# First modulation rows of a two-block kernel on four column groups, first norms summed on ScalarE, context and small vectors loaded behind them

### Which function is being tuned?

```python
def rms_norm(x, g):
    xf = x.astype(jnp.float32)
    y = xf * lax.rsqrt(jnp.mean(xf * xf, axis=-1, keepdims=True) + EPS)
    return (y * g.astype(jnp.float32)).astype(x.dtype)

def ada_terms(cvec, w_mod, b_mod):
    m = jax.nn.silu(cvec) @ w_mod + b_mod                  # (1024) @ (1024, 6144)
    m = m.reshape(m.shape[:-1] + (N_MOD, D_MODEL))
    return [m[..., i, None, :] for i in range(N_MOD)]

def modulate(x, g, shift, scale):
    return rms_norm(x, g) * (1.0 + scale) + shift

# first_block
    sh1, sc1, g1, sh2, sc2, g2 = ada_terms(c, w_mod[l], b_mod[l])
    cmod = ada_terms(c_ctx, w_mod[l], b_mod[l])
    h = modulate(x, norm1_g[l], sh1, sc1)
    hc = modulate(xc, norm1_g[l], cmod[0], cmod[1])
# hybrid_mixer
    q_a, k_a, v_a, qkv_d, z_d, a_f, a_b, b_f, b_b = jnp.split(h @ w_in, offs, axis=-1)
    cq_a, ck_a, cv_a, cqkv_d, cz_d, ca_f, ca_b, cb_f, cb_b = jnp.split(hc @ w_in, offs, axis=-1)
...
```

### What was edited?

- `ada_rows`: the two conditioning vectors are repeated to 32 columns, and the eight products of a unit go in turn to four groups of 32 output partitions, two products to a group, where one group of two partitions took all eight. ScalarE copies all 128 partitions, and `ada_sum` adds the groups and turns the result at once with a constant of two columns (`pick`); it stands behind the next unit's products.
- The norms' sums of squares: ScalarE squares the token rows as loaded and sums them in the same instruction (`token_norm`); the products with ones of `norm_sum` are gone for these two norms. VectorE copies the turned tokens out of PSUM instead of ScalarE.
- The context: its load is issued behind the eight modulation units, ahead of the first unit of `w_in`; it is turned, and its norm spread, behind the first two q products.
- Tables 1 to 3 of the vectors, the gates' constants and the two narrow weights (`wab`, `wrt`) are loaded over the SyncE queue behind the context, ahead of the first unit of `w_in`, instead of over ScalarE's queue; the 1.1 MB of `con2` ahead of that of d. The tables are turned behind the context, and the SiLU of `c_2` moves behind the copies of q, k and v.

```diff
--- before.py
+++ after.py
...
@@ -71,6 +71,7 @@
     allc[:, 256:384] = row < col
     allc[:, 384:640] = np.arange(256)[None, :]
     allc[:, 640] = i % 32 == 0
+    allc[:, 641] = i % 32 == 1
 
     def rotation(hd):
 
@@ -208,7 +209,7 @@
         m1 = sb("m1", [P, 48, 2])
         m2 = sb("m2", [P, 2, 48])
         amul = sb("amul", [P, 7, 8])
-        cs = sb("cs", [P, 8, 2])
+        cs = sb("cs", [P, 8, 32])
         cs2 = sb("cs2", [P, 8])
         wab = sb("wab", [P, KT, 16])
         wrt = sb("wrt", [P, KT, NE])
@@ -272,6 +273,7 @@
         G0 = 10240
         hT = at(G0, KT, 512)
         xraw = at(G0 + 4096, 4, D)
+        arows = at(G0, 2048)
         ctxT = at(G0 + 8192, KT, T)
         vrows = at(G0 + 10240, 512)
         ybuf = at(G0 + 10240, 4, 512)
@@ -352,6 +354,7 @@
         free = [sem(f"free{b}") for b in range(8)]
         landed = [sem(f"landed{s}") for s in range(RING)]
         unit_used = sem("unit_used")
+        ctx_landed = sem("ctx_landed")
         x_landed, v0_landed, v_landed = sem("x_landed"), sem("v0_landed"), sem("v_landed")
         con_landed, con1_landed, con2_landed = sem("con_landed"), sem("con1_landed"), sem("con2_landed")
         gc_landed, wab_landed, wrt_landed = sem("gc_landed"), sem("wab_landed"), sem("wrt_landed")
@@ -590,11 +593,21 @@
                 w = unit(("mod", 0, u)).rearrange("p (k n) -> p k n", k=KT)
                 bank = A.take(pe, ("ada", 0, u))
                 for k in range(KT):
-                    ins = mm(bank[0:2, 0:UW], cs[:, k, 0:2], w[:, k, :], start=k == 0, stop=k == KT - 1)
+                    g = 32 * (k % 4)
+                    ins = mm(bank[g:g + 32, 0:UW], cs[:, k, :], w[:, k, :], start=k < 4, stop=k >= 4)
                     if k == 0:
                         pay(ins)
                 owe()
                 A.done(("ada", 0, u), ins)
+
+            def ada_sum(u, bank):
+
+                A.moved(pe, ("ada", 0, u))
+                for j in range(2 * u, 2 * u + 2):
+                    ins = mm(bank[:, 2 * j:2 * j + 2], arows[:, j * P:(j + 1) * P], c_all("pick", 2), start=True, stop=True)
+                    if j == 2 * u:
+                        pay(ins)
+                return ins
 
             fills = [0]
 
@@ -690,16 +703,18 @@
                 A.done(name, ins)
 
 
-            pe.wait_ge(con_landed, 16)
-            pe.wait_ge(x_landed, 32)
-            for s in range(2):
+            def turn_tokens(s):
+
                 for tt in range(TT):
                     for kg in range(2):
                         bank = A.take(pe, ("xt", s, tt, kg))
                         for k in range(4):
                             ins = nc.tensor.transpose(bank[:, k * P:(k + 1) * P],
                                                       xraw[:, 2 * s + tt, (4 * kg + k) * P:(4 * kg + k + 1) * P], ident)
+                            if k == 0:
+                                pay(ins)
                         A.done(("xt", s, tt, kg), ins)
+
             def turn_vectors(name, tables):
 
                 bank = A.take(pe, name)
@@ -707,22 +722,19 @@
                     n = (V0_ROWS, V1_ROWS, V2_ROWS, V3_ROWS)[i]
                     ins = nc.tensor.transpose(bank[:, i * P:i * P + n], vrows[0:n, i * P:(i + 1) * P], ident[0:n, 0:n])
                 A.done(name, ins)
+            pe.wait_ge(con_landed, 16)
             pe.wait_ge(v0_landed, 16 * 12)
             turn_vectors("vec0", (0,))
-            norm_sum(0)
-            norm_sum(1)
+            pe.wait_ge(x_landed, 16)
+            turn_tokens(0)
             pe.wait_ge(cs_ready, 1)
+            adat = B.take(pe, "adat")
             for u in range(8):
                 ada_rows(u)
-            pe.wait_ge(v_landed, 16 * V_LOADS)
-            turn_vectors("vec", (1, 2, 3))
-            A.moved(pe, ("ada", 0, 7))
-            bank = A.take(pe, "adat")
-            for j in range(16):
-                ins = nc.tensor.transpose(bank[:, 2 * j:2 * j + 2], sq[0:2, j * P:(j + 1) * P], ident[0:2, 0:2])
-            A.done("adat", ins)
+                if u:
+                    ada_sum(u - 1, adat)
+            B.done("adat", ada_sum(7, adat))
             norm_spread(0)
-            norm_spread(1)
 
             def attention(tag, base, scores, values, pbuf, ptbuf):
 
@@ -775,6 +787,12 @@
                 for j in range(2):
                     proj(("q", 2 * u + j), w_in(u), j, hT, T)
                 owe()
+                if u == 0:
+                    pe.wait_ge(ctx_landed, 16)
+                    turn_tokens(1)
+                    norm_spread(1)
+                    pe.wait_ge(v_landed, 16 * V_LOADS)
+                    turn_vectors("vec", (1, 2, 3))
             w = w_in(2)
             pe.wait_ge(norm_out, norms[1]["out"])
             proj("k", w, 0, hT, 512)
@@ -1490,7 +1508,7 @@
 
             def vrow(table, row, ap):
                 n = ap.shape[0]
-                act.dma_start(rows[row:row + n, table * P:(table + 1) * P], ap).then_inc(v_landed if table else v0_landed, 16)
+                act.dma_start(rows[row:row + n, table * P:(table + 1) * P], ap).then_inc(v0_landed, 16)
 
             def tiles(ap):
                 return ap.rearrange("(a p) -> a p", p=P)
@@ -1505,16 +1523,6 @@
             for row, name in ((V_QG, "q_norm_g"), (V_KG, "k_norm_g")):
                 for half in range(2):
                     act.dma_start(rows[row:row + 1, half * HD:(half + 1) * HD], t[name]).then_inc(v0_landed, 16)
-            for s in range(2):
-                dst = (xT, ctxT)[s]
-                for tt in range(TT):
-                    for kg in range(2):
-                        n = ("xt", s, tt, kg)
-                        bank = A.full(act, n)
-                        ins = F(dst[:, 4 * kg:4 * kg + 4, tt * P:(tt + 1) * P],
-                                bank[:, :].rearrange("p (a b) -> p a b", a=4), ACT.Copy)
-                        A.free(n, ins)
-
             def split_hi(tag, i):
 
                 name = weights[tag][i // 2]
@@ -1546,8 +1554,15 @@
                     ins.then_inc(root_ready, 1)
                 else:
                     A.free(("ss", n), ins)
-                if n > 1:
-                    shift(n)
+                shift(n)
+
+            def token_norm(s):
+
+                act.wait_ge((x_landed, ctx_landed)[s], 16)
+                for tt in range(TT):
+                    F(sq[:, tt * D:(tt + 1) * D], xraw[:, 2 * s + tt, :], ACT.Square, accum_out=rr[:, s, tt:tt + 1]).then_inc(sq_ready, 4)
+                act.wait_ge(sq_ready, 8 * s + 8)
+                F(rr[:, s, :], rr[:, s, :], ACT.Sqrt, bias=EPS, scale=1.0 / D).then_inc(root_ready, 1)
 
             shifted = [0]
 
@@ -1565,45 +1580,23 @@
                             F(y, y, ACT.Identity, bias=N["shift"][:, k:k + 1]).then_inc(norm_out, 1)
 
             A.moved(act, "vec0")
-            F(cs[:, :, 0], v(0, V_C, 8), ACT.Silu)
-            F(cs[:, :, 1], v(0, V_CCTX, 8), ACT.Silu).then_inc(cs_ready, 1)
-            norm(0)
-            norm(1)
-
-
-            cw = t["ffn_conv_w"][0].rearrange("k (a p) -> k a p", p=P)
-            vrow(1, V_FW01, cw[0])
-            vrow(1, V_FW01 + 44, cw[1])
-            vrow(1, V_C2, tiles(t["c_2"][0]))
-            vrow(1, V_NMIX, t["norm_mix_g_2"].rearrange("l (a p) -> (l a) p", p=P))
-            vrow(1, V_NFFN, t["norm_ffn_g_2"].rearrange("l (a p) -> (l a) p", p=P))
-            vrow(2, V_FW2, cw[2])
-            vrow(2, V_FB, tiles(t["ffn_conv_b"][0]))
-            vrow(2, V_FIN1, tiles(t["final_norm_g"]))
-            vrow(2, V_FIN2, tiles(t["final_norm_g_2"]))
-            vrow(3, V_BADA, t["ada_b_2"][0:1].rearrange("l (a p) -> (l a) p", p=P))
-            vrow(3, V_BADA + 48, t["ada_b_2"][1:2].rearrange("l (a p) -> (l a) p", p=P))
-            vrow(3, V_ATTG2, t["att_out_g_2"][0:1].rearrange("l (a p) -> (l a) p", p=P))
-            vrow(3, V_ATTG2 + 4, t["att_out_g_2"][1:2].rearrange("l (a p) -> (l a) p", p=P))
-            vrow(3, V_RETG, t["ret_out_g_2"].rearrange("l (a p) -> (l a) p", p=P))
-            act.dma_start(con2[:, 0:C_ONE_W], t["constants"][:, C_ALL_W:C_ALL_W + C_ONE_W]).then_inc(con1_landed, 16)
-            for i, (f, b) in enumerate((("a_log_f", "a_log_b"), ("dt_bias_f", "dt_bias_b"))):
-                for j, name in enumerate((f, b)):
-                    act.dma_start(gconst[:, i, 4 * j:4 * j + 4], t[name].to_broadcast([P, 4])).then_inc(gc_landed, 16)
-            with nc.allow_non_contiguous_dma(reason="small"):
-                act.dma_start(wab[:, :, :], t["w_in"][0][:, 11 * UW:].rearrange("(k p) n -> p k n", p=P)).then_inc(wab_landed, 16)
-                act.dma_start(wrt[:, :, :], t["router_w_2"][0].rearrange("(k p) n -> p k n", p=P)).then_inc(wrt_landed, 16)
-
+            twice = cs[:, :, :].rearrange("p k (a b) -> p b k a", b=2)
+            for i, at_ in enumerate((V_C, V_CCTX)):
+                ins = F(twice[:, i, :, :], v(0, at_, 8).rearrange("p (k a) -> p k a", a=1).to_broadcast([P, 8, 16]), ACT.Silu)
```

(80 more changed lines are left out.)

### Where does the old version spend its time?

How to read it: one execution, slowest core, us unless ns; L and a number is a source line. 1 busy time by engine, 2 the same in 40 slices (tenths; PEclk the granted TensorE clock), 3 DMA queues, 4 the chain that set the end, 5 groups by cost and what they waited for, 6 DMA issues and landing times.

```text
span 2272.7 us, 32238 instructions
## 1 busy us (share of the span) xinstructions
PE 2131.7 (94%) x13028; PEld 1794.5 (79%) x13028; DVE 1329.9 (59%) x2171; ACT 979.9 (43%) x1431; POOL 47.5 (2%) x73
## 2 busy tenths in 40 slices
PE   7899798889999899899999988999999999999998
PEld 5645787788888787799998767878888878788887
DVE  0332156325554412478860234889898989888896
ACT  2222423212111212343421223767686867677774
POOL 0000022110000000000000000000000000000000
PEclk8999699999999799899999987999999999999998
DMA  9421012238777542258893021999898989899993
GB/s 285 136 75 56 19 58 76 95 112 274 257 235 235 167 148 93 67 195 293 292 302 118 13 77 51 345 317 349 306 358 310 371 293 380 284 365 316 327 346 116
DMA packets 313731, 483.66 MB, mean 213 GB/s; under 512 B 14461, under 2 KB 202318, under 8 KB 313294
## 3 DMA queue, kind: packets, MB, share of 16 engines
q1 hardware_dynamic: 309920, 478.53, 61.5%
q10 hardware_dynamic: 3630, 2.67, 0.4%
HBM read 480.10 MB, written 1.05 MB: 212 GB/s over the span
## 4 chain that ended last, share of the span: by engine, by line
PE 89%; DVE 6%; ACT 3%; issue 1%; DMA 0%; SPq 0%; DVEq 0%; ACTq 0%
PE bank L686 15%; PE bank L1307 11%; PE bank L1309 11%; PE bank L1308 11%; PE bank L1122 7%; PE bank L1143 3%; PE bank L1199 2%; PE bank L665 2%; PE bank L950 2%; PE bank L1078 2%; PE bank L1081 2%; PE bank L1085 2%; PE bank L734 1%; PE bank L593 1%; PE bank L1329 1%
## 5 line engine op out<-in xcount | busy, mean ns | idle before, releaser
L2514 DVE TENSOR_TENSOR ring_parts<-ring,ring_parts 128x1024 fp32r<-128x1024 f32 x480 | 583.5, 1224 | 94.6 <-ACT ring_parts L1896 57.7
L1896 ACT ACTIVATE ring_parts<-ring 128x1024 fp32r<-128x1024 f32 x480 | 509.0, 1062 | 185.2 <-PE bank L1309 184.7
L686 PE MATMUL bank<-arena,ring 128*128 128x256 f32 (+1 forms) x1360 | 343.4, 411 | 7.0 <-ACT arena L1565 3.2
L686 PEld LDWEIGHTS bank<-arena,ring 128*128 128x128 f32 x1360 | 260.8, 194 | 78.6 <-issue 42.7
L1307 PE MATMUL bank<-ring_parts,xg_parts 128*128 128x512 f32 (+1 forms) x768 | 297.4, 387 | 24.0 <-DVE ring_parts L2514 15.4
L1309 PE MATMUL bank<-ring_parts,xg_parts 128*128 128x512 f32 (+1 forms) x768 | 290.5, 378 | 0.0
L1308 PE MATMUL bank<-ring_parts,xg_parts 128*128 128x512 f32 (+1 forms) x768 | 290.3, 378 | 0.0
L1307 PEld LDWEIGHTS bank<-ring_parts,xg_parts 128*128 128x128 f32 x768 | 147.7, 192 | 52.1 <-issue 24.1
L1309 PEld LDWEIGHTS bank<-ring_parts,xg_parts 128*128 128x128 f32 x768 | 147.4, 192 | 26.7
L1308 PEld LDWEIGHTS bank<-ring_parts,xg_parts 128*128 128x128 f32 x768 | 147.8, 192 | 25.3
L1122 PE MATMUL bank<-arena,ring 128*128 128x256 f32 x704 | 159.1, 385 | 1.2 <-ACT arena L1565 1.2
(11 more groups left out here) (354 smaller groups left out, 3314.5 us busy)
## 6 DMA issues: line engine op xcount, KB each, us to landing
ring<-in_moe_w_up_dram SPq DMA_DIRECT2D x176, 512.0 KB, 5.8
ring<-in_moe_w_gate_dram SPq DMA_DIRECT2D x152, 512.0 KB, 5.5
ring<-in_moe_w_down_dram SPq DMA_DIRECT2D x152, 512.0 KB, 5.5
ring<-in_ada_w_dram SPq DMA_DIRECT2D x48, 1024.0 KB, 5.3
ring<-in_w_in_dram SPq DMA_DIRECT2D x39, 1024.0 KB, 5.7
ring<-in_w_mod_dram SPq DMA_DIRECT2D x24, 1024.0 KB, 5.4
ring<-in_w_up_dram SPq DMA_DIRECT2D x22, 1024.0 KB, 5.2
ring<-in_w_out_dram SPq DMA_DIRECT2D x12, 1024.0 KB, 5.3
```

Source lines behind the costliest of these rows:

```text
L686: ins = mm(bank[:, 0:width], w[:, k, j * P:(j + 1) * P], h[:, k, 0:width], start=k == 0, stop=k == KT - 1)
L1896: F(wH[n % AHEAD], raw[n % HALVES], ACT.Copy).then_inc(wh_ready, 1)
L2514: V.tensor_tensor(wL[n % AHEAD], raw[n % HALVES], wH[n % AHEAD], ALU.subtract).then_inc(wl_ready, 1)
```

### How long did it take before?

| | |
|---|---|
| median of 3 runs | 2268.1 us |
| lowest and highest | 2266.5 and 2268.22 us |
| the profiled execution | 2274.51 us, its span 2272.7 us |
| mean granted TensorE clock | 0.943 |

### What was expected?

The prediction took the start as bound by TensorE in order, then by DMA. q 28 us earlier, less 7 given back, made 21 us, taken as 20: 2248 us, range 2241 to 2257.

### Faster or slower?

The kernel now needs 0.57% less time.

| | kernel before | changed kernel |
|---|---|---|
| median, same chip | 2268.16 us (8 runs) | 2253.89 us (8 runs) |
| lowest and highest | 2264.2 and 2274.4 us | 2245.64 and 2265.26 us |
| span and clock of the profiled execution | 2272.7 us, 0.943 | 2257.2 us, 0.944 |

The ratio is 0.9943, 95% interval 0.992 to 0.9967: faster by 14.3 us in the medians, 7.5 to 18 us by the interval. The first four variants ran on a third chip beside the kernel before, but not beside the changed kernel, so in the time they are set against it by their ratios to the kernel before.

A forecast was written before the change was run, and what follows sets the result against it.

The forecast's parts named there:

- The main cause: Start of the kernel: TensorE's savings make the stage bound by DMA, q starting 28 us earlier than 67.34.
- some 2 us for the small ones: SyncE queue before q: the 20 small loads behind the context add some 2 us ahead of the first w_in unit.
- the forecast's 39.5: Start of q: near 39.5 us, after eight units, context, small loads and the first w_in unit.
- land near 31: Opening loads: constants, x and eight units, 9.8 MB, take 29 us, so the last lands near 31 us.
- the way to a slower kernel: Small loads hold the queue, 2 us or more each: q near 75 us, about 2280 us; slower given 0.03.
- The terms given back: Around the first q products: context's turning 3.1 us, its spread and vectors' turning 1, half clock some 3; 7 in all.
- The half clock after idling: First q products: a half clock after the idle wait gives back some 3 us.
- Everything behind simply shifts: All behind the start: bound by TensorE or by chains that shift, so the start's gain reaches the end.
- The forecast 20 us: Whole kernel: net gain 28 - 7 = 21 us, taken as 20 for more ScalarE work ahead of the attention norms.

The follow-up runs named there:

- The first four variants: Changed kernel with: first w_in unit ahead of small loads (0.9919); one column group (0.9961); x norm's sums back on TensorE (0.9973); the last two together (0.9999).

### Why the direction was right and the start 6 us too early

The prediction said 2248 us (2241 to 2257), 20 us faster than before; the median was 2253.89, 14.3 us faster (ratio 0.9943, interval 0.992 to 0.9967), and on a second chip 13.8 us (0.9945).

**The main cause, and it was forecast.** The forecast was that the opening turns from bound by TensorE to bound by the loads. Before, TensorE worked through it in program order: sums of squares from 18.72 us, eight modulation units for 30.52 us from 33.28 us, and the q projection at 67.34 us, while the weights arrived at 338 GB/s. After the change the modulation starts at 13.14 us, the products of a unit take 1.07 us (1.94 at half clock) instead of about 3.8, and they wait for their data or nearly so. TensorE then stands idle until the first `w_in` unit is there, and q starts at 45.26 us, 22.1 us earlier. With two of its savings on TensorE undone together (the four column groups of the modulation, and the x norm's sums on ScalarE) q started at 57.97 us: the rest of the change, with the context's turning and norm put behind the first q products, makes up 9.4 us, and the two savings 12.7. Either of the two by itself brings nearly all of the 12.7: with one column group put back q started only 2.6 us later, with the x norm's sums back on TensorE no later (45.29 us). With both undone the attention norm's first reciprocal, the first landmark behind the moved work, started 10.8 us later, and the kernel took as long as before the change (ratio 0.9999, interval 0.9983 to 1.0014). Each saving is hidden behind the wait for that unit as long as the other is there. How much of a saving is hidden depends on when the unit comes: with the unit issued ahead of the small loads, the return to one group moved q by 7.7 us instead of 2.6 (47.69 against 39.95 us).

The Trainium skill ("TensorE: Matmul & The Clock Gate", section "Why this matters for your kernels") says that small-M products whose outputs lie in different 32-partition strips run at the same time, and gives 2.38 times for three of them. These traces agree, with the eight products of a unit on four strips in 1.07 us against 3.64 us on one, 3.4 times.

**The step that missed: "some 2 us for the small ones".** The prediction put the start of q at 39.5 us, by the bytes of all that is loaded up to the first `w_in` unit, with this term for the 20 small loads between the context and that unit. SyncE issued them one after another from 28.06 to 39.85 us, 11.8 us: 3.7 us of that was one issue that stood while large loads still moved at 335 to 349 GB/s, and from 32.59 us the last 18 went out at 0.29 to 0.55 us each, 7.3 us, while the queue ran empty: 41 GB/s from 35 to 39.9 us. Only then was the `w_in` unit issued, and into the empty queue it took 5.3 us to land, not the 3.1 us of its bytes at full rate. With that one unit issued ahead of the small loads, and nothing else changed, q started at 39.95 us and the reciprocal 5.3 us earlier (80.30 against 85.61 us); the ratio was 0.9919 (0.9895 to 0.9943) against 0.9943 and 0.9945, which fits in size but isn't clear of the noise. That q at 45.26 us was held by the rate of the bytes or by the norm of x is thereby out.

That 39.95 lies so near the forecast's 39.5 is luck, for this variant has no small load ahead of the unit, and the terms without them give about 37. What held q there is a path that the sum left out: the last modulation unit began at 33.87 us, where the forecast had it land near 31, and its products, the sums, the norm's spread, and the first norm product and shift took another 6.1 us. A part of the later landing is a pause that the change itself opened: SyncE waits for the first small vectors before the second modulation unit, and with the context's load gone from ahead of them the queue ran dry, 18 and 112 GB/s from 9 to 10 and from 10 to 11 us against 353 and 351 in the kernel before, some 1.6 us of loading. What filling it would be worth no run shows.

The trace of the kernel before had the numbers for it. The prediction named the mechanism, but only as the way to a slower kernel: at 2 us or more a load, from the 1.23 us that the router's load took to issue, q would start near 75 us (its own terms give about 77). In its main sum the issues have no place beyond the 2 us. They came to 0.59 us a load (11.8 us for 20), and in the kernel before ScalarE's queue had issued the same 20 loads and one more from 33.33 us to the end of the router's at 43.40, 10 us in all:

```profile
33.33 0.70 ACTq L1493 DMA_DIRECT2D arena<-in_ffn_conv_w_dram  x2
```

They lie on the path because the unit that TensorE needs next stands behind them in one instruction stream. The Trainium skill ("DMA: Bandwidth & Descriptors", section "Rules for kernel authors") says that to spread loads over issuing engines brings no bandwidth and "only saves sequencer issue time"; by that rule, moving these loads from ScalarE's queue onto the one that issues the weights gives such a saving back. The traces agree: the issues stood on the path, and their place in the order alone was worth 5.3 us at the reciprocal.

**The terms given back were near in size.** Forecast: 7 us; measured: 6.3. The context's turning, its norm's spread and the vectors' turning leave a gap of 4.4 us between the first q products and the next (from 54.33 to 58.75 us; forecast 4.1). It is made up otherwise than forecast: the context's turning takes TensorE 1.91 us, not 3.1, and for 1.66 us TensorE waits for VectorE, which copies the turned context out and takes the norm's reciprocal. The half clock after idling made the first q products take 9.07 us, where they took 7.14 us with both savings on TensorE undone and 7.15 us with one group and the unit ahead, the clock full in both: 1.9 us (forecast 3). ScalarE's extra work ahead of the attention norm, a table load and the SiLU, cost nothing: from the copy of v to the first reciprocal it is 5.9 us in both kernels. Together 22.1 - 4.4 - 1.9 = 15.8 us, the shift of the reciprocal (101.32 to 85.61 us, 15.7).

**"Everything behind simply shifts" holds only within what can be seen.** From the reciprocal to the end of the profiled spans it is 2171.4 us before and 2171.6 after, but 2166.7 us in the second profile of the changed kernel and 2161.8 to 2176.7 in the variants, with no order by variant. That wandering is as large as the effects, so a loss of 1 to 3 us behind the start can't be excluded: the medians gained 13.8 and 14.3 us of 15.7. With both savings on TensorE undone it was 0.1 us of 4.9, just outside the interval; what took that is open. The forecast 20 us and the measured 14.3 differ by 5.7: 5.8 us are the start of q, and the rest, gains and losses of a microsecond each way, lies within this wandering.

### What carries over to other kernels?

When a change turns a stage from bound by compute to bound by loads, price the loads' instruction stream and not only their bytes: list what the issuing engine does between the last load and the one that is needed next, at the issue time of each, and put the needed load ahead of the small ones. Two savings on one engine that share a limit behind them are not worth their sum: here either alone brought nearly the whole, and the second added 0 to 2.6 us at q; ask for each what the stage would wait for without it, with the other in place. And a stage that now waits can hand its successor a TensorE at half clock: here that took back 1.9 of the 22.1 us.

### What did the runs show of the hardware beyond what was expected?

- The issue of a small load can stand as long as that of a large one while 1 MB loads are still moving: the 1 MB context's took 4.25 us and the first gate constant's, of 2 KB, 3.73 us, against 0.43 to 0.55 us for the other three gate constants right behind it. With the `w_in` unit issued ahead of the small loads, the two small ones that followed it stood 3.74 and 3.87 us in their turn. That the issues wait for room in the queue is the reading that fits; no run isolates it.
- A 1 MB load issued into an empty queue landed 5.3 us after its issue began, with two more right behind it, where in a full stream TensorE got one every 3.0 us.
- The same 32 TensorE instructions of the norm's sums took 4.58 us in one variant and 6.96 us in another, though they began 0.17 us apart and behind the same work; and the two modulation units behind the slower ones took 8.93 us against 7.12 us elsewhere. The 6.96 us are also what 32 of these instructions took in the kernel before, where the granted clock was 0.50. But in the slower variant the rows say full clock throughout,

```profile
16.00:18.00 2.00, 2.00 (x11) 2.00 (x11) 0.00 (x0) 1.82 (x3) 0.00 (x0) 1.00 1.10 349
18.00:21.50 3.50, 3.50 (x18) 3.48 (x19) 0.00 (x0) 0.00 (x0) 0.00 (x0) 1.00 1.10 347
```

while eleven TensorE instructions in 2 us are 0.6 of the pace of the other's fifteen in 1.6 us (windows of the variant with both parts undone; columns: us, busy time and instructions of PE, PEld, DVE, ACT, POOL, granted clock, DMA share, GB/s). What slowed them is not shown; in a stage this short a row of the clock is to be read together with the durations.
